# Placing the experts' results: weights by slot, high and low parts, and a matrix of ones and zeros in the dense part's format

## The edit

The product of gates and places is taken apart. `slot_of` holds ones and zeros (is this slot the token's) in `fp32r`, and `slot_gate` holds one gate for each slot. When `y_sb` is complete, ScalarE multiplies it by `slot_gate` and rounds it to `fp32r` (the high part), and VectorE subtracts that from the product (the low part). A placing is then, for each half of the columns, two `fp32r` products that add up in PSUM. The placings stand behind up units 2 and 4 instead of 1 and 3, the gathering behind 6 instead of 5. `y_parts` lies where `xs` lies, and `slot_of` where `gain_bc` lies.

```diff
+            y_parts = sb("y_parts", [P, 2, D], f32r, placed)
...
+            slot_gate = sb("slot_gate", [P, 1], f32, moe)
...
+            slot_of = sb("slot_of", [P, T], f32r, picked)
...
+            def y_high(j, sums, short=False):
+                act.wait_ge(y_free_a, j + 1)
+                act.wait_ge(y_free_d, sums)
+                act.wait_ge(w_built, 4 * j + 3)
+                n = SHORT if short else CAP
+                a.activation(y_parts[0:n, 0, :], y_sb[0:n, :], ACT.Copy, scale=slot_gate[0:n, 0:1]).then_inc(y_part_hi, 1)
...
             with act.Fori(0, middle) as i:
                 step(i + 2)
                 copy_y(i + 2)
+                y_high(i + 2, i + 2)
...
-            def add_y(j):
+            def y_low(j, short=False):
+                dve.wait_ge(y_part_hi, j + 1)
+                n = SHORT if short else CAP
+                v.scalar_tensor_tensor(out=y_parts[0:n, 1, :], in0=y_sb[0:n, :], scalar=slot_gate[0:n, 0:1], in1=y_parts[0:n, 0, :].bitcast(f32),
+                                       op0=ALU.mult, op1=ALU.subtract).then_inc(y_part_lo, 1)
+
+            def add_y(j, short=False):
+                y_low(j, short)
                 for t in range(NT):
                     dve.wait_ge(y_placed, 2 * j + t + 1)
                     v.tensor_tensor(x[:, t, :], banks2[3][:], x[:, t, :], ALU.add).then_inc(y_added, 1)
...
-                dve.wait_ge(w_built, 2 * j + 1)
-                v.tensor_scalar(slot_n[:], slot_n[:], float(CAP), None, ALU.add)
-                v.tensor_tensor(w_T[0:CAP, 0, :], w_T[0:CAP, 0, :], w_T[0:CAP, 1, :], ALU.add).then_inc(w_built, 1)
+                dve.wait_ge(w_built, 4 * j + 1)
+                v.tensor_scalar(slot_of[0:CAP, :], place[0:CAP, 0, 0, :], slot_n[0:CAP, 0:1], None, ALU.is_equal)
+                v.tensor_reduce(slot_gate[0:CAP, :], w_T[0:CAP, :, :].rearrange("p c m -> p (c m)"), AX.X, ALU.add).then_inc(w_built, 1)
+                dve.wait_ge(w_built, 4 * j + 2)
+                v.scalar_tensor_tensor(out=slot_of[0:CAP, :], in0=place[0:CAP, 0, 1, :], scalar=slot_n[0:CAP, 0:1], in1=slot_of[0:CAP, :].bitcast(f32),
+                                       op0=ALU.is_equal, op1=ALU.add).then_inc(w_built, 1)
+                dve.wait_ge(w_built, 4 * j + 3)
+                v.tensor_scalar(slot_n[:], slot_n[:], float(CAP), None, ALU.add).then_inc(w_built, 1)
...
                 for half in range(2):
-                    last = t_.matmul(bank[6 + half], w_T[0:n, 0, t * P:(t + 1) * P], y_sb[0:n, HALF * half:HALF * half + HALF],
-                                     start=True, stop=True)
+                    for part in range(2):
+                        last = t_.matmul(bank[6 + half], slot_of[0:n, t * P:(t + 1) * P], y_parts[0:n, part, HALF * half:HALF * half + HALF],
+                                         start=part == 0, stop=part == 1)
                 last.then_inc(y_placed, 1)
...
                 for k in range(KD):
-                    if k == 1:
-                        pe.wait_ge(y_free_a, j + 1)
-                        pe.wait_ge(y_free_d, sums)
-                        pe.wait_ge(w_built, 2 * j + 2)
+                    if k == 2:
+                        pe.wait_ge(w_built, 4 * j + 3)
+                        pe.wait_ge(y_part_lo, j + 1)
                         place_y(j, 0, short)
-                    if k == 3:
+                    if k == 4:
                         pe.wait_ge(y_added, 2 * j + 1)
                         place_y(j, 1, short)
-                    if more and k == 5:
+                    if more and k == 6:
                         pe.wait_ge(y_added, 2 * j + 2)
                         gather_tokens(j + 2, short_ahead)
```

More of the change, by code:

```diff
@@ L100, in yoco_kernel @@
         x = sb("x", [P, NT, D])
+        with ExitStack() as placed:
+            y_parts = sb("y_parts", [P, 2, D], f32r, placed)
         xs = sb("xs", [P, NT, D])
@@ L188, in yoco_kernel @@
             w_T = sb("w_T", [P, 2, T], f32, moe)
-            sb("pad_w_T", [P, NG * T - NT * CAP - 2 * T], f32, moe)
+            slot_gate = sb("slot_gate", [P, 1], f32, moe)
+            sb("pad_w_T", [P, NG * T - NT * CAP - 2 * T - 8], f32, moe)
             down_0 = sb("down_0", [P, 2 * D], f32, moe)
@@ L195, in yoco_kernel @@
             tokT = sb("tokT", [P, NG, KD, 32], f32, moe)
+        with ExitStack() as picked:
+            sb("to_gain", [P, 2 * WIDTH + NG * T + 2 * D], f32, picked)
+            slot_of = sb("slot_of", [P, T], f32r, picked)
         with ExitStack() as entry:
@@ L245, in yoco_kernel @@
         gmoe_loaded, xsg_ready, rows_ready = (sem(n) for n in ("gmoe_loaded", "xsg_ready", "rows_ready"))
-        tok_gathered, sel_n_built, y_free_a, y_free_d, y_placed, y_added, w_built, slots_ready, diag_built, place_done, place_ready = (sem(n) for n in ("tok_gathered", "sel_n_built", "y_free_a", "y_free_d", "y_placed", "y_added", "w_built", "slots_ready", "diag_built", "place_done", "place_ready"))
+        tok_gathered, sel_n_built, y_free_a, y_free_d, y_placed, y_added, w_built, y_part_hi, y_part_lo, slots_ready, diag_built, place_done, place_ready = (sem(n) for n in ("tok_gathered", "sel_n_built", "y_free_a", "y_free_d", "y_placed", "y_added", "w_built", "y_part_hi", "y_part_lo", "slots_ready", "diag_built", "place_done", "place_ready"))
         sell_built, sell_T, selT_ready, yhi_done, ylo_done, scattered = (sem(n) for n in ("sell_built", "sell_T", "selT_ready", "yhi_done", "ylo_done", "scattered"))
@@ L832, in _ @@
             copy_y(0)
+            y_high(0, 1)
             step(1)
             copy_y(1, short=True)
+            y_high(1, 1, True)
             with act.Fori(0, middle) as i:
@@ L837, in _ @@
                 copy_y(i + 2)
+                y_high(i + 2, i + 2)
             step(middle + 2, next_short=True)
             copy_y(middle + 2)
+            y_high(middle + 2, middle + 2)
             step(middle + 3)
             copy_y(middle + 3, short=True)
+            y_high(middle + 3, middle + 2, True)
             step(middle + 4)
             copy_y(middle + 4)
+            y_high(middle + 4, middle + 3)
             step(middle + 5, next_short=True)
             copy_y(middle + 5)
+            y_high(middle + 5, middle + 4)
             for half in range(2):
@@ L1429, in weights_by_slot @@
             def weights_by_slot(j):
-                dve.wait_ge(w_built, 2 * j)
+                dve.wait_ge(w_built, 4 * j)
                 for c in range(2):
@@ L1498, in _ @@
             expert_hid(1, short=True)
-            add_y(1)
+            add_y(1, True)
             expert_hid(2)
@@ L1507, in _ @@
             expert_hid(middle + 3, short=True)
-            add_y(middle + 3)
+            add_y(middle + 3, True)
             expert_hid(middle + 4)
@@ L2028, in spread_places, with step @@
                 last.then_inc(place_done, 1)
-            def step(j, sums, short=False, next_short=False, more=True, short_ahead=False, first=False):
+            def step(j, short=False, next_short=False, more=True, short_ahead=False, first=False):
                 for k in range(KD):
@@ L2087, in _ @@
             middle = pe.value_load(rounds[0:1, 0:1], min_val=1, max_val=NE * (ROUNDS - 1) + 1)
-            step(0, 1, next_short=True, first=True)
-            step(1, 1, short=True)
+            step(0, next_short=True, first=True)
+            step(1, short=True)
             with pe.Fori(0, middle) as i:
[L2091 to L2095, removed]
+                step(i + 2)
+            step(middle + 2, next_short=True)
+            step(middle + 3, short=True)
+            step(middle + 4, short_ahead=True)
+            step(middle + 5, next_short=True, more=False)
             last_job(middle + 6)
```

## The program it belongs to

```python
def _moe(xn, router, w_gu, w_down):
    """Top-2-of-8 SwiGLU experts; softmax over the two selected logits."""
    logits = (xn @ router).astype(jnp.float32)
    top_v, top_i = lax.top_k(logits, TOP_K)
    w = jax.nn.softmax(top_v, axis=-1)
    gates = jnp.sum(w[..., None] * jax.nn.one_hot(top_i, N_EXPERTS, dtype=jnp.float32), axis=-2)
    y = jnp.zeros_like(xn)
    for e in range(N_EXPERTS):
        y = y + gates[..., e:e + 1].astype(xn.dtype) * _swiglu(xn, w_gu[e], w_down[e])
    return y
```

## Where the time went without the edit

| | |
|---|---|
| median of 3 runs | 1257.42 us (1256.52 to 1258.36) |
| the profiled execution | 1257.62 us, its span 1255.7 us |
| TensorE busy (PE) | 1233.9 us, 98% |
| VectorE (DVE), ScalarE (ACT) | 418.1 us, 33%; 269.0 us, 21% |
| HBM read | 423.78 MB, 338 GB/s over the span |
| mean granted clock of TensorE | 0.995 of full speed |
| chain that ended last | PE 96%, DVE 2%, ACT 1%, issue 1%, DMA 0% |

### Profiler output for the unedited kernel

One profiled execution on the slowest core, in us unless ns is written; L12 is line 12 of the kernel. 1 busy time (PEld: TensorE's weight loads), 2 busy tenths in 40 slices (PEclk: granted clock), 3 DMA queues, 4 the chain that ended last, 5 costly groups with the idle time before them and its releaser, 6 DMA issues.

```text
span 1255.7 us, 23859 instructions
## 1 busy us (share of the span) xinstructions
PE 1233.9 (98%) x10659; PEld 641.4 (51%) x10659; DVE 418.1 (33%) x708; ACT 269.0 (21%) x394; POOL 17.0 (1%) x47
## 2 busy tenths in 40 slices
PE   8999999999999999999999999999999999999987
PEld 7988888888888633333433333333333333333322
DVE  6896655676765601302100300120200030030022
ACT  6765544455565200000010000000000000000001
POOL 2000000000000100000000000000000000000000
PEclk9999999999999999999999999999999999999989
DMA  9654656555525899999999999999999999999995
GB/s 346 205 192 138 212 186 200 188 181 168 194 75 209 361 416 374 419 418 429 428 429 428 429 430 394 383 406 430 429 430 429 428 430 428 429 415 422 430 429 213
DMA packets 81841, 426.29 MB, mean 339 GB/s; under 512 B 4296, under 2 KB 47408, under 8 KB 57936
## 3 DMA queue, kind: packets, MB, share of 16 engines
q1 hardware_dynamic: 81184, 423.64, 84.0%
q0 software_dynamic: 384, 1.15, 0.2%
q10 hardware_dynamic: 176, 0.05, 0.0%
HBM read 423.78 MB, written 1.05 MB: 338 GB/s over the span
## 4 chain that ended last, share of the span: by engine, by line
PE 96%; DVE 2%; ACT 1%; issue 1%; DMA 0%; ACTq 0%; DVEq 0%; POOLq 0%; POOL 0%
PE bank L1941 40%; PE bank L1968 13%; PE bank L1592 8%; PE bank L1558 6%; PE bank L1560 5%; PE bank L1559 5%; PE bank L1974 5%; PE bank L1591 4%; PE bank L1984 2%; PE bank L2019 2%; PE bank L2011 1%; PE bank L1672 1%; PE bank L1595 0%; PE bank L1849 0%; DVE hid_e L1372 0%
## 5 line engine op out<-in xcount | busy, mean ns | idle before, releaser
L1941 PE MATMUL bank<-ring,tokT 128*32 128x512 f32 (+1 forms) x5376 | 511.8, 539 | 2.0 <-DVE hid_e L1372 2.0
L1941 PEld LDWEIGHTS bank<-ring,tokT 128*32 128x32 f32 x5376 | 175.6, 110 | 336.0 <-issue 327.7
L1968 PE MATMUL bank<-ring,hT 128*32 128x512 f32 x1536 | 171.4, 592 | 0.0
L868 DVE TENSOR_TENSOR w_lo<-raw,w_hi 128x2048 fp32r<-128x2048 f32 x62 | 141.8, 2289 | 50.4 <-ACT w_hi L522 50.1
L1592 PE MATMUL bank<-act_parts,w_hi 128*128 128x512 f32 x368 | 127.5, 396 | 0.0
L522 ACT ACTIVATE w_hi<-raw 128x2048 fp32r<-128x2048 f32 x62 | 118.4, 1913 | 28.2 <-PE bank L1560 28.2
L800 ACT ACTIVATE silu_e<-bank 128x1024 f32<-128x1024 f32 x8 | 8.2, 1024 | 497.3 <-PE bank L1941 497.3
L1968 PEld LDWEIGHTS bank<-ring,hT 128*32 128x32 f32 x1536 | 51.5, 110 | 111.8 <-issue 111.8
L1385 DVE TENSOR_TENSOR y_sb<-bank,yc_part 32x512 f32<-32x512 f32 x10 | 6.8, 683 | 282.8 <-ACT yc_part L815 282.7
L1591 PE MATMUL bank<-act_parts,w_lo 128*128 128x256 f32 x322 | 89.8, 279 | 0.0
L1391 DVE TENSOR_TENSOR x<-bank,x 128x1024 f32<-128x1024 f32 x14 | 17.1, 1225 | 194.1 <-PE bank L2019 194.1
(11 more groups left out here) (342 smaller groups left out, 1130.5 us busy)
## 6 DMA issues: line engine op xcount, KB each, us to landing
ring<-in_moe_w_gu SPq DMA_DIRECT2D x128, 1792.0 KB, 14.6
ring<-in_moe_w_down SPq DMA_DIRECT2D x54, 2048.0 KB, 16.3
raw<-in_mlp_w_gu SPq DMA_DIRECT2D x22, 1024.0 KB, 4.9
raw<-in_mlp_w_down SPq DMA_DIRECT2D x11, 1024.0 KB, 4.9
raw<-in_lru_w_in SPq DMA_DIRECT2D x8, 1024.0 KB, 10.8
raw<-in_w_kvf SPq DMA_DIRECT2D x8, 1024.0 KB, 5.2
raw<-in_fox_w_qg SPq DMA_DIRECT2D x8, 1024.0 KB, 5.2
raw<-in_lru_w_out SPq DMA_DIRECT2D x4, 1024.0 KB, 7.7
```

The lines of the kernel that those rows point to most:

```text
L868: v.tensor_tensor(split_of(u)[1][:, :], raw[:, u % RAW, :], split_of(u)[0][:, :].bitcast(f32), ALU.subtract).then_inc(lo_done, 1)
L1941: last = t_.matmul(b[32 * t:32 * t + 32, 0:N1 if s else N0], tokT[:, g, k, :], of_tile[:, t, 4:7, :] if s else of_tile[:, t, 0:4, :], star ...
L1968: last = t_.matmul(y_ab_ps[32 * t:32 * t + 32, :], hidden_of(u, r, t % 2), of_row(r, (t // 2) * HALF), start=u == 0 and r == 0, stop=u == ...
```

## Measured

Faster: a run takes 0.74% less time than it did.

| | before | after |
|---|---|---|
| median | 1257.33 us | 1248.77 us (1247.1 to 1249.77) |
| ratio | | 0.9926, 95% interval 0.9913 to 0.994 |
| the profiled execution, its span | 1257.62 us, 1255.7 us | 1248.70 us, 1246.8 us |
| PE busy | 1233.9 us | 1221.1 us |

A forecast was written before the change was run, and what follows sets the result against it. TensorE and the weight transfers were taken to bound the expert part together, tied by an eight-slot weight ring. Of 11 us saved on TensorE, 8 to 10 us could reach the end: 1248.8 us, range 1245.5 to 1254.0.

The forecast's parts named there:

- TensorE saves 0.8 us for each of 14 placings, 11 us: Expert part, TensorE: a placing's four float matmuls, 1.91 to 1.92 us, become four at 0.23 us plus 0.2 us changeover.
- The small waits for y stay about as they are: Placing after a full job: 2.5 us more copy work, about 3 us more cover; the 0.39 us wait stays, few jobs only.
- One to three microseconds of the 11 are lost to transfers: Whole expert part: 8 to 10 of 11 us reach the end; some may be lost waiting for weight slots after short jobs.
- The transfers move up by 3 to 5 us in their dip: Around 800 us, weight transfers at 339 GB/s wait for slots TensorE frees, so they move up 3 to 5 us.
- Some 5 us of slack are left at the end: Kernel end: transfers stop about halfway through 1232 to 1240 us, TensorE works to about 1245; some 5 us slack.
- the longer chain stalls TensorE in every job: ScalarE and VectorE chain stalls TensorE over 1.6 us per job, transfers give nothing: 1258 us, not faster; within 0.2% chance 0.05.

## Review

### Why the prediction was right

The forecast was 1248.8 us, 8.6 us faster, and 1248.77 us was measured. The main cause of the gain is the cheaper placing: with plain float32 products it held TensorE for 1.91 to 1.92 us, with two `fp32r` products per half for 1.12 to 1.13 us, 14 times. The main cause that it is not larger is the weight transfers: with 14.7 MB less to transfer the changed kernel took 1243.98 us, and the kernel before, treated the same, 1257.74 us. That the sum met the median so closely is luck, because steps missed in opposite directions: the transfers took 5.0 us instead of 1 to 3 us, 1.05 us of small waits went that had been expected to stay, and in the traces the first 64 matmul records behind TensorE's 4.5 us wait for the last job's hidden values took 8.77 us instead of 9.85 us, as the clock was low for a shorter time. From the first job's transpose of hidden values to the first copy of the last result the traces add up: 11.1 + 1.05 + 1.1 - 5.0 = 8.2 us, where 8.3 us were measured; the other 0.6 us of the 8.9 us of the spans lie ahead of it.

- **TensorE saves 0.8 us for each of 14 placings, 11 us.** Right: 0.79 us each, 11.1 us. The start-to-start time of the dense part's products, 0.23 us for 512 columns, was the right price: dropping the low product, the second of the two for each half, in all 14 placings, with the lighter transfers, took the time from 1243.98 to 1237.54 us (6.5 us in the traces), where 28 x 0.23 us make 6.4 us. On why plain float costs so much more, the Trainium skill, "FP8 and Floating Point Precision", section "TensorE Precision Notes", says that true FP32 takes four passes through the array. The trace agrees roughly: as an estimate, eight passes at 0.23 us and 0.2 us to change over would be 2.0 us, and two plain products took 1.91 us; four of the `fp32r` kind took 1.12 us.
- **The small waits for y stay about as they are.** Wrong: three waits of 0.26, 0.40 and 0.39 us went, as the longer chain ends just in time, at 1182.51 us for a placing at 1182.66 us. That is 1.05 us more saved. The prediction's own figures said so: 0.39 us of waiting, 2.5 us more of chain and 3 us more of cover leave no wait. Moving the placings of the kernel before to the later position, and nothing else, took its waits for y away too, but gave only 1255.68 us against 1257.45 us (by the interval, 0.1 to 3.0 us), so the position is not the main cause.
- **One to three microseconds of the 11 are lost to transfers.** This term was mis-sized. With both kernels on lighter transfers the stretch from the first job's transpose of hidden values to the last job's shrank by 12.2 us, with the full ones by 8.9 us; the end of the kernel, which shrank by 1.1 us with the lighter ones, grew by 0.6 us. Together 5.0 us were lost, and the medians say 4.8 us. The reason was named nearly rightly: it is in a short job (at most 64 tokens), not after it, that a unit takes TensorE less time than its weights take to come. Its down unit is 3.4 us of products for 2.1 MB, which are 4.9 us at 430 GB/s, and two such units stood 4.85 us apart. TensorE waited 0.84, 1.21 and 0.70 us around 953 to 963 us, and once more, 1.21 us, in the last job, whose units are as short.
- **The transfers move up by 3 to 5 us in their dip.** Right: from 760 to 820 us they went from 377, 410 and 351 GB/s (three stretches of 20 us) to 429, 427 and 365, which is 83 GB/s x 20 us / 430 GB/s = 3.9 us of transfer time. A second, smaller dip from 1120 to 1140 us, which the prediction had not looked at, went from 400 to 429 GB/s and gave 1.3 us.
- **Some 5 us of slack are left at the end.** Too much: transfers ended at about 1236.4 us before and 1230.1 us after (8 us times the shares 0.55 and 0.76, from the start of the window), 6.3 us earlier, while TensorE's last products ended 8.9 us earlier. Only 2.6 us of the slack could be used, as the unit before the last one then had to wait for its own weights.
- **What was feared, that the longer chain stalls TensorE in every job.** It did not, at the chosen position. At the old position it did in five of seven jobs, by 1.43 to 2.94 us: there the changed kernel took 1262.62 us, 0.4% slower than before the change (1258.40 us in the same runs).

On the rate that these transfers run into, about 430 GB/s in the saturated stretches, the Trainium skill, "DMA: Bandwidth & Descriptors", section "Where 436 GB/s comes from", puts the ceiling of the 16 ports at 435.2 GB/s. The trace agrees: with the DMA share at 1.00 to 1.01 no stretch of 20 us passed 432 GB/s.

### What to carry to other kernels

When TensorE and the weight stream are both busy all the time, price a saving on TensorE first, and then ask where the transfers still have holes: here 12 us saved came out as 8.6 us, and the next 6.5 us as 0.2 us. Leaving out some of the bytes, in the old and the new kernel alike, measures this directly. When a cheaper product needs its operand prepared by other engines, move it behind enough independent work: one unit too early turned a gain of 8.6 us into a loss of some 4 us.

### What the runs showed of the hardware

- A wait of TensorE costs more than its length once it is long. In the kernel with the new placings at the old position, waits of 2.84, 2.94 and 2.93 us were followed by stretches in which the granted clock was 0.53 to 0.91 of full speed over 3 us, that is partly at the lower level of 1.2 GHz, and each lost about 1.7 us more; behind waits of 1.43 and 1.72 us the clock stayed at 1.00. I had expected only the waits.
- The same happens once in all of these kernels, behind the 4.5 us wait for the last job's transposes. How much is lost there differed: the same 64 records behind it took 9.85 us before the change, 9.83 us with the lighter transfers and 9.89 us with the placings moved, at a granted clock of 0.50 in the first 4 us, which is the lower level of 1.2 GHz. In the changed kernel, with full or lighter transfers, they took 8.77 us, at 0.57 and 0.60; without the low product and with full transfers 9.47 us, and with the placings at the old position 9.25 us. This is one trace of each kernel, and why the low clock lasted longer in some is not shown.
- Two matmuls less in each placing changed the median by 0.2 us with the full transfers and by 6.4 us with the lighter ones. The price of a piece of work depends on what runs beside it, and not on its own length alone.
